# Prompt attention: output rows turned in their own banks, copies ahead of exponentials, two steps moved

**Profiler page.** The page is one execution under the profiler, slowest core; times in us unless marked ns, Lnnn a source line. Parts: engine busy times, 40 slices in busy tenths (PEclk is TensorE's granted clock), DMA queues, the critical chain, the costliest instruction groups (busy, mean ns, idle before and its releaser), DMA issues. The chain is left out here.

```text
span 2419.2 us, 44912 instructions
## 1 busy us (share of the span) xinstructions
PE 2279.2 (94%) x17646; PEld 2065.4 (85%) x17646; DVE 1199.8 (50%) x2114; ACT 924.3 (38%) x1637; POOL 147.1 (6%) x197
## 2 busy tenths in 40 slices
PE   7999999999888799999999999999998888999997
PEld 7999999777556599999999999988775557999997
DVE  6433265336665555342453333753466654743425
ACT  5223252324435554222452233432243455632333
POOL 0000010002222000000000000100112200000000
PEclk8999999999989899999999999999898999999999
DMA  5323334226866543232333233431467746332333
GB/s 134 82 69 92 100 98 151 71 88 189 251 188 181 173 126 82 69 97 78 105 76 101 69 87 93 124 120 53 132 207 231 239 132 196 88 88 69 87 104 93
DMA packets 384957, 290.97 MB, mean 120 GB/s; under 512 B 51808, under 2 KB 368392, under 8 KB 384272
## 3 DMA queue, kind: packets, MB, share of 16 engines
q1 hardware_dynamic: 368128, 234.08, 34.2%
q0 software_dynamic: 16128, 54.54, 7.2%
q10 hardware_dynamic: 528, 0.02, 0.0%
HBM read 274.99 MB, written 13.58 MB: 119 GB/s over the span
## 5 line engine op out<-in xcount | busy, mean ns | idle before, releaser
L222 PE MATMUL ps<-h_hi,w_hi 128*128 128x288 f32 x2400 | 716.7, 299 | 16.4 <-PEq L177 10.4
L223 PE MATMUL ps<-h_lo,w_hi 128*128 128x288 f32 x2400 | 708.2, 295 | 0.0
L224 PE MATMUL ps<-h_hi,w_lo 128*128 128x288 f32 x2400 | 708.1, 295 | 0.0
L222 PEld LDWEIGHTS ps<-h_hi,w_hi 128*128 128x128 f32 x2400 | 450.4, 188 | 23.7 <-issue 16.9
L246 DVE TENSOR_TENSOR w_lo<-w_raw,w_hi 128x2048 fp32r<-128x2048 f32 x143 | 327.8, 2292 | 262.0 <-ACT w_hi L240 261.6
L223 PEld LDWEIGHTS ps<-h_lo,w_hi 128*128 128x128 f32 x2400 | 450.6, 188 | 1.0
L224 PEld LDWEIGHTS ps<-h_hi,w_lo 128*128 128x128 f32 x2400 | 450.3, 188 | 0.0
L240 ACT ACTIVATE w_hi<-w_raw 128x2048 fp32r<-128x2048 f32 x143 | 272.9, 1908 | 125.9 <-PE ps L224 77.5
L222 PE MATMUL ps<-f_a_hi,w_hi 128*128 128x288 f32 x1024 | 302.7, 296 | 0.0
L224 PE MATMUL ps<-f_a_hi,w_lo 128*128 128x288 f32 x1024 | 301.6, 295 | 0.0
L223 PE MATMUL ps<-f_a_lo,w_hi 128*128 128x288 f32 x1024 | 301.5, 294 | 0.0
(11 more groups left out here) (365 smaller groups left out, 3226.1 us busy)
## 6 DMA issues: line engine op xcount, KB each, us to landing
w_raw<-in_w_ffn_in SPq DMA_DIRECT2D x132, 512.0 KB, 5.2
w_raw<-in_w_ffn_out SPq DMA_DIRECT2D x80, 512.0 KB, 4.9
sa_vn<-in_cache_sb_v SPq DMA_DIRECT2D x256, 128.0 KB
w_raw<-in_w_in SPq DMA_DIRECT2D x52, 512.0 KB, 4.5
sa_vn<-in_cache_win_v SPq DMA_DIRECT2D x96, 128.0 KB
w_raw<-in_w_out SPq DMA_DIRECT2D x24, 512.0 KB, 7.6
sa_kn_early<-in_cache_win_k POOLq DMA_DIRECT2D x72, 128.0 KB
sa_vn<-in_cache_win_v SPq DMA_DIRECT2D x16, 512.0 KB
```

The lines of the kernel that those rows point to most:

```text
L222: pe.matmul(out, stat_hi, mov_hi, start=start, stop=False, skip_group_check=True)
L223: pe.matmul(out, stat_hi, mov_lo, start=False, stop=False, skip_group_check=True)
L224: return pe.matmul(out, stat_lo, mov_hi, start=False, stop=stop, skip_group_check=True)
```

**Timings so far.**

| what | value |
|---|---|
| time, median of 3 runs | 2414.48 us (2412.24 to 2419.23) |
| time of the profiled execution | 2420.88 us |
| span of the profiled execution | 2419.2 us |
| TensorE matmul busy | 2279.2 us, 94% |
| VectorE busy | 1199.8 us, 50% |
| ScalarE busy | 924.3 us, 38% |
| mean granted TensorE clock | 0.973 of full speed |
| stretch 720 to 840 us of the first layer: PE / DVE / ACT busy of each 20 us | 15.5 / 13.2 / 11.5, 15.3 / 10.6 / 11.3, 17.6 / 11.4 / 12.4, 18.3 / 14.4 / 10.3, 15.4 / 8.1 / 10.8, 13.8 / 9.6 / 10.8 |

**Task.**

```python
# windowed attention (kind "window"): the three dilated branches, combined, are one softmax
# with the logarithm of the number of branches that see a key as its mask
o = softmax(q @ k.T * HEAD_DIM ** -0.5 + mask) @ v
# stick-breaking attention (kind "stick")
z = q @ k.T * HEAD_DIM ** -0.5 + bias
log_beta = where(valid, log_sigmoid(z), -inf)
log_keep = where(valid, log_sigmoid(-z), 0)
later = cumsum(log_keep, reverse=True) - log_keep
o = exp(log_beta + later) @ v
...
mixed = concatenate([ha, hb, hc, hd], -1)
return mixed @ w_out
```

**Patch.** Output rows are turned into the upper 256 columns of their own output bank (final_bank) and not into the shared turning bank; they have a semaphore of their own for the turn, and the next block's first product in that bank waits for ScalarE's copy of them. On ScalarE the copy of turned weights stands ahead of the stick exponential within a step. The sample window's row exponential is issued one side step earlier. In the output projection, VectorE subtracts the second part of the first weight slot after three low parts of the activations, not ahead of them.

```diff
--- before.py
+++ after.py
@@ -2131,7 +2131,7 @@
 
 def prompt_plan():
 
-    turn_at, out_at, final_at, events, outs = {}, {}, {}, {}, {}
+    turn_at, out_at, final_at, events, outs, finals = {}, {}, {}, {}, {}, []
     for u, (i, h, kind) in enumerate(PROMPT_UNITS):
         t = u + 3
         turn_at.setdefault(t, []).append(u)
@@ -2142,18 +2142,17 @@
     for t in range(ticks):
         for u in turn_at.get(t, ()):
             events["unit", u] = len(events)
-        for i, kind in final_at.get(t, ()):
-            events["final", i, kind] = len(events)
+        finals += final_at.get(t, ())
     for t in range(ticks):
         for u in out_at.get(t, ()):
             outs[u] = len(outs) + 1
     return dict(turn_at=turn_at, out_at=out_at, final_at=final_at, events=events, outs=outs, ticks=ticks,
                 turned_units=sorted(range(len(PROMPT_UNITS)), key=lambda u: events["unit", u]),
-                finals=sorted((k for k in events if k[0] == "final"), key=lambda k: events[k]))
+                finals=finals)
 
 
 PA_SEMS = ("consts scores_done z_ready negated row_ready abs_done exp_done ln_done f_done sum_done scanned a_ready "
-           "masked turned turn_free out_done inverse rows_ready final_copied ones_ready stored out_weights0 out_weights1 split_hi split_lo")
+           "masked turned turn_free out_done inverse rows_ready final_turned final_copied ones_ready stored out_weights0 out_weights1 split_hi split_lo")
 
 
 def prompt_attention(nc, E, M, l, I, O, C, side):
@@ -2165,7 +2164,7 @@
     nth = [sum(units[x][2] == units[u][2] for x in range(u)) for u in range(len(units))]
     slot_of = {u: x % 2 for x, u in enumerate(G["turned_units"])}
     earlier = {u: G["turned_units"][x - 2] if x >= 2 else None for x, u in enumerate(G["turned_units"])}
-    final_no = {(k[1], k[2]): x for x, k in enumerate(G["finals"])}
+    final_no = {k: x for x, k in enumerate(G["finals"])}
     S = part(M["mx"], "pa")
     ps = E["ps"]
 
@@ -2195,6 +2194,10 @@
     def out_bank(i, kind):
         banks = PROMPT_OUT[0 if kind == "window" else 1]
         return ps[:, banks[i % len(banks)], 0:W4]
+
+    def final_bank(i, kind):
+        banks = PROMPT_OUT[0 if kind == "window" else 1]
+        return ps[:, banks[i % len(banks)], W4:2 * W4]
 
     def load_consts(sp):
         sp.dma_start(win_mask[:], C["win_mask"]).then_inc(S["consts"], 16)
@@ -2276,19 +2279,18 @@
                 if h == 0 and i == 0:
                     pe.wait_ge(M["mx"]["gl_head_out"], HEAD_TURNS)
                 if h == 0 and i >= back:
-                    pe.wait_ge(S["rows_ready"], final_no[i - back, kind] + 1)
+                    pe.wait_ge(S["final_copied"], final_no[i - back, kind] + 1)
                 for c in range(i + 1):
                     mm = pe.matmul(out_bank(i, kind)[:, h * HD:(h + 1) * HD], pT[:, slot_of[u], c * P:(c + 1) * P],
                                    v[:, c, h * HD:(h + 1) * HD], start=(c == 0), stop=(c == i), skip_group_check=True)
                 mm.then_inc(S["out_done"], 1)
             for i, kind in G["final_at"].get(t, ()):
-                e, x = events["final", i, kind], final_no[i, kind]
-                event_room(pe, e)
+                x = final_no[i, kind]
                 pe.wait_ge(S["rows_ready"], x + 1)
                 for pair in range(2):
-                    mm = pe.transpose(ps[:, TURN[e % len(TURN)], pair * P:(pair + 1) * P],
+                    mm = pe.transpose(final_bank(i, kind)[:, pair * P:(pair + 1) * P],
                                       rows[:, x % 2, pair * P:(pair + 1) * P], E["ident"][:])
-                mm.then_inc(S["turned"], 1)
+                mm.then_inc(S["final_turned"], 1)
             yield
 
     def vector_program(dve):
@@ -2333,7 +2335,7 @@
                         dve.wait_ge(S["inverse"], i + 1)
                     dve.wait_ge(S["out_done"], G["outs"][u])
                     if x >= 2:
-                        dve.wait_ge(S["turned"], events[G["finals"][x - 2]] + 1)
+                        dve.wait_ge(S["final_turned"], x - 1)
                     if kind == "window":
                         dve.tensor_tensor(rows[:, x % 2].rearrange("p (h d) -> p h d", h=H),
                                           out_bank(i, kind).rearrange("p (h d) -> p h d", h=H),
@@ -2347,11 +2349,6 @@
 
     def scalar_program(act):
         for t in range(G["ticks"]):
-            u = t - 2
-            if 0 <= u < len(units) and units[u][2] == "stick":
-                zu = z[:, u % PZ, 0:width(u)]
-                act.wait_ge(S["scanned"], nth[u] + 1)
-                act.activation(zu, zu, ACT.Exp).then_inc(S["a_ready"], 1)
             for u in G["turn_at"].get(t, ()):
                 e, w = events["unit", u], width(u)
                 act.wait_ge(S["turned"], e + 1)
@@ -2359,12 +2356,17 @@
                     act.wait_ge(S["out_done"], G["outs"][earlier[u]])
                 act.activation(pT[:, slot_of[u], 0:w], ps[:, TURN[e % len(TURN)], 0:w],
                                ACT.Copy).then_inc(S["turn_free"], 1)
+            u = t - 2
+            if 0 <= u < len(units) and units[u][2] == "stick":
+                zu = z[:, u % PZ, 0:width(u)]
+                act.wait_ge(S["scanned"], nth[u] + 1)
+                act.activation(zu, zu, ACT.Exp).then_inc(S["a_ready"], 1)
             for i, kind in G["final_at"].get(t, ()):
-                e, chunk = events["final", i, kind], 4 if kind == "window" else 6
-                act.wait_ge(S["turned"], e + 1)
+                chunk = 4 if kind == "window" else 6
+                act.wait_ge(S["final_turned"], final_no[i, kind] + 1)
                 act.activation(M["mixT"][:, chunk:chunk + 2, i * P:(i + 1) * P],
-                               ps[:, TURN[e % len(TURN)], 0:2 * P].rearrange("p (k t) -> p k t", k=2),
-                               ACT.Copy).then_inc(S["turn_free"], 1)
+                               final_bank(i, kind).rearrange("p (k t) -> p k t", k=2),
+                               ACT.Copy).then_inc(S["final_copied"], 1)
             if t < len(units):
                 i, h, kind = units[t]
                 w, s = width(t), nth[t]
@@ -2777,7 +2779,7 @@
                            ACT.Copy).then_inc(S["free_a"], 1)
 
     def scalar_behind(act, t):
-        for q in rows_at(t, 1):
+        for q in rows_at(t, 0):
             act.wait_ge(S["negated"], q["row"] + 1)
             act.activation(zw[:, q["g"]], zw[:, q["g"]], ACT.Exp, bias=mx[:, q["g"]:q["g"] + 1], scale=-1.0,
                            accum_out=total[:, q["g"]:q["g"] + 1]).then_inc(S["row_ready"], 1)
@@ -3018,7 +3020,7 @@
                 if half == 1:
                     split_lo(dve, S, E, 1, 1)
                 for c in range(KC):
-                    if half == 0 and c == 0:
+                    if half == 0 and c == 3:
                         dve.tensor_tensor(split_part(E["w_lo"], 1), split_part(E["w_raw"], 1),
                                           split_part(E["w_hi"], 1).bitcast(F32), ALU.subtract).then_inc(S["part_lo"], 1)
                     dve.wait_ge(S["mix_hi"], KC * half + c + 1)
```

**Forecast.** TensorE was taken to bound the stretch. 3 + 1.5 + 2.3 + 0.7 = 7.5 us a layer, the second layer a little lower, made 13 us: 2414.5 - 13 gives about 2401 us, between 2392 and 2411.

**Effect.** Faster: a run takes 1.2% less time than it did.

The change made the kernel faster: 2382.96 us (median of 4 executions, 2380.37 to 2389.57) against 2416.86 us before in the same comparison, a ratio of 0.9877 with a 95% interval from 0.9839 to 0.9915. Applied to the 2412.56 us that 18 further executions of the kernel before gave as their median (2400.31 to 2420.05), the ratio is 29.7 us, between 21 and 39.

The account below looks back on a forecast made before the run.

Parts of the forecast that it names:

- half of the stops at the output rows survives as gain: Turns of finished output rows in prompt attention: of 4.6 us of TensorE waits for ScalarE, 2.3 us a layer gained.
- The second layer, which the forecast marked down: Second pass of the loop: gain taken a little below the first's 7.5 us, for lack of the same luck.
- The sample row's exponential: Turns of the sample row: issued one step earlier, it fits ScalarE's idle time, saving about 3 of 3.7 us.
- TensorE stands still only where ScalarE or VectorE is late: The stretch the change acts on: the end waits for TensorE, which stops only for those two engines; no size given.
- The slow matmuls behind a stop: Score pair after the sample row's stop, 2.07 us against 1.13 before it: 1.5 us of such slow matmuls credited.
- The output projection: 1.23 us subtraction moves behind three low parts; TensorE starts earlier, catches up at the fourth chunk: 0.7 us gained.
- The way to the other side: Stick exponentials wait behind copies, delaying turns 0.5 us in each of 32 steps: near 2418 us; slower given 0.04.

**Why the prediction had the direction right and the size wrong.**

The forecast was 2401 us, 13 us less than before, between 2392 and 2411; the kernel took 2382.96 us. The main cause of the outcome is the one that was named: TensorE no longer stops for ScalarE while it turns output rows and sample rows. From the first prompt score to the output projection its idle time fell from 49.5 to 30.4 us in both layers, 19.1 us, and the matmuls of the same stretch took 8.0 us less at a higher clock. Both were sized too low.

- **That half of the stops at the output rows survives as gain and the rest turns into other waits on the busy ScalarE: this step failed.** It priced 2.3 us a layer. With only the banks changed 8.1 us of idle time went in the two layers, with only the copy moved 7.7, so about 4 us a layer. ScalarE was busy only 71 of 127 us there. It was late for the turns because its copy was queued behind an exponential that waited for VectorE's scan, not because it lacked time. With only the banks changed, 0.9 us came back in the wait for the sample row's exponential (3.7 to 4.6 us), and that wait goes with the whole change. The second layer, which the forecast marked down, had the same stops and lost as much idle time (24.7 to 15.1 us) as the first (24.8 to 15.3).
- **The sample row's exponential, 3 of 3.7 us gained by one step earlier, since a weight copy still queues: mis-sized.** With it moved alone 8.7 us of idle time went in the two layers, 4.4 us a layer, and the kernel took 16.5 us less. The whole 3.7 us was gained, because the product behind those turns does not read that weight copy: it reads weights that VectorE had copied earlier (TensorE's weight loads for it began 0.17 us behind those of the turns). And a second stop was overlooked: 1.3 us at the first sample row, where the exponential stood in front of ScalarE's copy of keys.
- **That TensorE stands still only where ScalarE or VectorE is late: too narrow.** In prompt attention before the change it also waited 3.6 and 3.5 us a layer for loads of sample values; after it, 5.0 and 4.0 us, so a part of the gain went there.
- **The slow matmuls behind a stop, 1.5 us a layer: mis-sized.** From the sample row's turns to the next step's it took 4.91 us before and 2.55 us with the exponential moved, 2.36 us a layer (2.37 in the second). A stop of 1.8 us at an output row's turn in the first layer had such a tail as well, which the forecast left out: a score pair of 384 columns behind it took 1.65 us, its like before it 0.91. The granted clock was 0.50 from 803.6 to 810.4 us, behind the one stop, and 0.51 from 769.4 to 772.8 us, behind the other; with the row's exponential moved alone it was 1.00 at the former place. TensorE's clock has two levels, 1.2 and 2.4 GHz, says the Trainium skill, "TensorE: Matmul & The Clock Gate", section "What's actually happening", and the trace agrees: the same pair of matmuls took 2.07 and 1.12 us. How far such tails add up is less sure: over both stretches the matmuls took 8.0 us less with the whole change, but only 2.0 us less in the one trace with the exponential alone.
- **The output projection, 0.7 us a layer because TensorE starts earlier: gained, then given back.** The stop ahead of it shrank from 3.51 to 2.65 us, but the stop for the third weight tile, whose load landed late, grew from 0.95 to 2.70 us. The projection took 2.1 and 2.2 us longer than before. What was overlooked is that the issue of that load waits for the moved subtraction: it began 0.56 us behind the first product before and 1.99 us behind it after. Not all of the longer stop is this part's: with only the row exponential moved, and the subtraction left where it was, the stop at the third tile was 2.06 us, as TensorE came to it 14.6 us behind the first product (15.6 before, 14.6 with the whole change). No run leaves the subtraction alone in its old place, so whether moving it costs or saves time is not shown.
- **The way to the other side, stick exponentials late behind copies: it did not happen.** With only the copy moved, TensorE's idle time fell by 7.7 us and the kernel took 6.4 us less.
- **No allowance for a stretch that varies by itself.** The profiled execution of before took 2420.88 us, against a median of 2412.56 us over 18 others. Of the 37.1 us between the two spans, 27.1 lie in that stretch and 4.3 are given back in the projection; 13.4 lie in the mixing ahead of the prompt attention, where nothing was changed (last section). So 13.4 us of that difference is not counted as the change's.

The banks and the early copy are two remedies for one stop. The Trainium skill, "Perfetto Trace Analysis", section "Matmuls", asks that independent groups rotate through different PSUM banks so that one group's evacuation overlaps the next; here that agrees, since own banks alone took 14.2 us off. But the copy moved up within the same bank did most of it in idle time (7.7 against 8.1 us), and the whole change without the copy took 2382.68 us, the same as with it. In time the two alone lie further apart, 6.4 against 14.2 us; the intervals of their ratios overlap (0.9954 to 0.9995 and 0.9915 to 0.9964), and why the times differ more than the idle time was not shown.

What stays open is a share of the measured 29.7 us. Stops and matmuls in the stretch, less what the projection gave back, are 22.8 us in the profiled executions, within the interval of 21 to 39 us; where the rest lies was not settled. The granted clock of an execution had a mean of 0.977 to 0.978 in the four kernels with the sample row's exponential early (18 executions), and 0.973 to 0.976 in the other four (48 executions). So a higher clock comes with that part, but one trace of each kernel does not show whether it lies in this stretch alone.

**What to carry to other kernels.**

When an engine with spare time holds up the bounding one, look at what stands in front of the awaited instruction in its queue: an instruction that waits for a third engine is the first to move back, and long work whose operand is ready goes into the idle time ahead of it. Price such a stop in full unless a row names the wait that takes its place, and add the matmuls behind it that run at the lower clock. Where two edits remove the same wait, try each alone, and before a gain is read off two traces, compare a stretch that was not changed. Before an instruction is moved back, look for everything that waits for it: here the load of a later weight tile did.

**What was not expected of the hardware.**

The mixing ahead of the prompt attention runs the same program in both layers and in all kernels here, yet its length varied by 12 us among the six passes that were measured. In the execution with only the copy moved, the windows of the first and the second layer are as follows (columns: length, busy time (instructions) of PE, PEld, DVE, ACT and POOL, granted clock, DMA share, GB/s):

```profile
523.04:699.98 176.94, 158.14 (x1661) 112.46 (x1661) 117.88 (x259) 65.84 (x143) 44.68 (x56) 0.97 0.74 222
1698.83:1883.44 184.61, 168.78 (x1660) 118.62 (x1660) 117.90 (x259) 66.00 (x143) 44.51 (x56) 0.91 0.71 213
```

Prompt attention started at 712.2 us in the trace before, at 706.8 us with only the row exponential moved, 700.0 with only the copy, 703.6 with only the banks and 706.1 with banks and copy. That one part of the change brings this gain is therefore not borne out: it comes with parts that touch nothing ahead of that start. Within one execution the same matmuls were busy for 158.1 us at a granted clock of 0.97 and for 168.8 us at 0.91. Before it was 188.85 and 186.56 us, after 184.57 and 177.45 us. The passes repeat one another, too. Over the 70 us that end 7 us ahead of prompt attention, in slices of 10 us, the granted clock went through one sequence (0.90, 0.93, 1.00, 0.93 or 0.94, 0.72 or 0.73, 0.83, 0.97) in nine of the sixteen passes of the eight traces, and stayed at 1.00 in four. The same stretch can thus run either way, and that alone moves an execution by as much as a good part of this change is worth. What decides it was not shown.
